# A decoder trunk on one core: the first mixer's input projection in another order

## The chip, the core and the metric

The kernel runs on one core of a Trainium2 chip. The metric is the device time of one execution in microseconds (us), as the median of several runs. All numbers are float32.

## The reference

The reference is a trunk of four residual layers on 256 tokens of width 1024. Only the first layer, the mixer, is touched:

```python
hn = rmsnorm(h, norm_mix_e[i])
proj = hn @ w_in_e[i]                              # 1024 -> 3 * 512
uv = jax.nn.gelu(proj[..., :2 * A_WIDTH])
u, v = uv[..., :A_WIDTH], uv[..., A_WIDTH:]
z = proj[..., 2 * A_WIDTH:]
a_out = chunked_sgu(u, v, ...)     # u * (w_spatial applied to rmsnorm(v), 8 heads, chunks of 128, plus a bias)
b_out = pool_mixer(z, ...)         # window means minus z, then w_pool per group, then a scale
h = h + jnp.concatenate([a_out, b_out], axis=-1) @ w_out_e[i]
```

After it come a dense SwiGLU layer, a convolution layer and a top-2-of-8 expert layer. The experts take most of the time.

## The kernel before

**Staging of weights.** Every large weight is cut into units of 128 x 2048 numbers (1 MB). The units are numbered in the order of their use: 0 to 5 are the input projection (two units for each 512 columns: rows 0 to 511 and rows 512 to 1023), 6 to 9 the output projection, 10 to 42 the dense layer, 43 to 54 the convolution layer, and then the experts. SyncE (SP) requests unit u into `raw` slot u mod 3 (line 302), once VectorE has split unit u - 3 (it waits on `lo_split`). Small tables are requested between the units from the same queue (lines 291 to 299).

**Splitting.** A float32 product is made of three fast ones. ScalarE (ACT) copies a unit, rounded, into `w_hi` (`split_unit`, line 414); VectorE (DVE) subtracts to get the rest, `w_lo` (line 745). TensorE (PE) then adds upper by upper, rest by upper and upper by rest. `w_hi` and `w_lo` are rings of six slots, so the split of unit u waits for `w_used` to reach u - 5. Each engine runs its own list of instructions in the order in which it is written, and `splits(n)` in a list means "split the units up to n - 1 here". Splits and the small work of the mixer thus share one queue on ScalarE and one on VectorE.

**The mixer on TensorE.** The products of units 0 and 1 (the direct branch u) go to banks 4 and 5, units 2 and 3 (v, the gate values) to banks 6 and 7, units 4 and 5 (z, the pooling branch) to banks 0 and 1, by `pair`. Then come `spatial(0)` (line 1369), the pooling products with the band matrices (lines 1381 to 1383), `spatial(1)`, the pool map (line 1390), and the output projection: unit 6 for the first 128 tokens, the transposes of the gated branch (`turn_gated`, line 1399), unit 6 for the other 128 tokens, unit 7 for all (`by_parts`, line 1237), and `pair([8, 9])` (lines 1219 to 1221).

**ScalarE meanwhile**, in this order: splits of units 3 to 5, the gelu of u (line 486), splits 6 and 7, the gelu of v (line 490), its squares (line 493) and the root (line 433), splits 8 and 9, the copy of z (line 498), the two copies of the pooled values (line 502), the scaled copies of the pool map (line 507), the copies of the transposed gated branch (line 512), then splits 10 to 13. Gelu and square root lie in different function tables of ScalarE; each change of table is an instruction of its own in the trace (ACT_TABLE_LOAD).

**VectorE meanwhile**: rests of units 3 to 7, the normalising of v (line 818), rests 8 and 9, `spatial_gate(0)` (line 825), the rests of the pool map (line 834), `spatial_gate(1)`, the rests of the gated branch (line 841), rests 10 and 11.

## Time and profile before

| | us |
|---|---|
| median of 3 runs | 1380.95 (1380.63 to 1381.04) |
| the profiled execution | 1379.41 |
| its span in the trace | 1377.6 |
| mean granted TensorE clock, as a share of full speed | 0.994 |
| TensorE busy | 1355.8 |
| VectorE busy | 1096.5 |
| ScalarE busy | 915.3 |

The profiled execution's own time is 1.54 us under the median, and its span is 1.8 us under its own time. A busy TensorE in the trace says that a matrix product was under way, not that each ran at its peak. Consecutive products overlap, so that the pace of a group is read from start to start and not from the duration of one product. In a timeline row the bracket at the end tells how long the engine was idle before and what it waited for.

### The profile page before, as it was taken

What the parts mean: (1) busy time and instruction counts of PE and PEld (TensorE: products, weight loads), DVE (VectorE), ACT (ScalarE), POOL (GpSimd) and SP (SyncE); (2) the same over time, 40 slices, a digit from 0 to 9 for tenths busy, and PEclk for the clock granted to TensorE, in tenths of its full rate; (3) what the DMA queues carried; (4) which work ended last, traced back from release to release, by engine and by line L of the source; (5) the groups of instructions that cost most, each with busy time, mean ns of one, the idle gap of its engine ahead of it and who ended that gap; (6) DMA issues with size and microseconds to landing.
All of it is one profiled execution on the core that took longest, in us unless ns stands there. A gap on an engine that the chain in (4) does not pass through costs nothing.

```text
span 1377.6 us, 18020 instructions
## 1 busy us (share of the span) xinstructions
PE 1355.8 (98%) x6303; PEld 1127.1 (82%) x6303; DVE 1096.5 (80%) x934; ACT 915.3 (66%) x829; POOL 94.4 (7%) x73
## 2 busy tenths in 40 slices
PE   9999999999999999999999999999999999999997
PEld 7888888888788888888888888888888888888885
DVE  5655444479769889889888988988898898889886
ACT  6653334468556778677777867777786777768675
POOL 1000000048000000000000000000000000000400
PEclk9999999999999999999999999999999999999999
DMA  9535555350268999999999999999999999999993
GB/s 344 211 134 195 193 192 194 132 214 5 89 238 332 366 376 360 399 381 349 409 380 373 361 398 380 348 398 385 373 368 393 376 357 391 388 367 380 358 395 159
DMA packets 62241, 428.45 MB, mean 311 GB/s; under 512 B 7041, under 2 KB 7425, under 8 KB 12290
## 3 DMA queue, kind: packets, MB, share of 16 engines
q1 hardware_dynamic: 58320, 414.35, 77.0%
q0 software_dynamic: 3600, 13.11, 2.9%
q10 hardware_dynamic: 290, 0.57, 0.1%
q8 instruction: 20, 0.33, 0.1%
q14 instruction: 11, 0.09, 0.0%
HBM read 420.14 MB, written 7.86 MB: 311 GB/s over the span
## 4 chain that ended last, share of the span: by engine, by line
PE 90%; DVE 6%; ACT 2%; DMA 1%; issue 0%; ACTq 0%; SPq 0%; DVEq 0%
PE bank L1219 25%; PE bank L1221 25%; PE bank L1220 25%; DVE bank L915 3%; PE bank L1698 3%; PE bank L1654 2%; PE bank L1237 2%; PE bank L1624 1%; PE bank L1623 1%; PE bank L1627 1%; DMA raw<-trunk_dram 1%; DVE w_lo L745 1%; ACT w_hi L414 1%; PE bank L1684 0%; PE bank L1675 0%; PE bank L1530 0%
## 5 line engine op out<-in xcount | busy, mean ns | idle before, releaser
L1184 DVE TENSOR_TENSOR w_lo<-raw,w_hi 128x2048 fp32r<-128x2048 f32 x192 | 428.9, 2285 | 38.4 <-ACT w_hi L701 38.3
L1219 PE MATMUL bank<-w_hi,xT_hi 128*128 128x512 f32 (+1 forms) x1144 | 448.2, 392 | 0.0
L1221 PE MATMUL bank<-w_hi,xT_lo 128*128 128x512 f32 (+1 forms) x1144 | 442.5, 387 | 0.0
L1220 PE MATMUL bank<-w_lo,xT_hi 128*128 128x512 f32 (+1 forms) x1144 | 442.2, 387 | 0.0
L701 ACT ACTIVATE w_hi<-raw 128x2048 fp32r<-128x2048 f32 x192 | 351.3, 1911 | 12.6 <-DMA raw<-experts_dram 12.6
L751 DVE TENSOR_TENSOR w_lo<-raw,w_hi 128x2048 fp32r<-128x2048 f32 x144 | 321.9, 2283 | 15.8 <-ACT w_hi L420 15.8
L420 ACT ACTIVATE w_hi<-raw 128x2048 fp32r<-128x2048 f32 x144 | 267.0, 1942 | 10.7 <-DMA raw<-experts_dram 8.7
L1221 PEld LDWEIGHTS bank<-w_hi,xT_lo 128*128 128x128 f32 x1144 | 214.9, 188 | 44.1
L1220 PEld LDWEIGHTS bank<-w_lo,xT_hi 128*128 128x128 f32 x1144 | 215.2, 188 | 41.6
L1219 PEld LDWEIGHTS bank<-w_hi,xT_hi 128*128 128x128 f32 x1144 | 215.0, 188 | 41.3
L1219 PE MATMUL bank<-w_hi,hT_hi 128*128 128x512 f32 x468 | 182.1, 389 | 0.0
L1220 PE MATMUL bank<-w_lo,hT_hi 128*128 128x512 f32 x468 | 182.1, 389 | 0.0
L1221 PE MATMUL bank<-w_hi,hT_lo 128*128 128x512 f32 x468 | 182.1, 389 | 0.0
L745 DVE TENSOR_TENSOR w_lo<-raw,w_hi 128x2048 fp32r<-128x2048 f32 x54 | 124.3, 2321 | 52.0 <-ACT w_hi L414 52.0
L414 ACT ACTIVATE w_hi<-raw 128x2048 fp32r<-128x2048 f32 x54 | 101.4, 1914 | 69.0 <-PE bank L1221 39.2
L693 ACT ACTIVATE act_tmp<-bank 128x512 f32<-128x512 f32 x32 | 19.1, 596 | 150.0 <-PE bank L1221 150.0
L1221 PEld LDWEIGHTS bank<-w_hi,hT_lo 128*128 128x128 f32 x468 | 87.8, 188 | 18.2
L1219 PEld LDWEIGHTS bank<-w_hi,hT_hi 128*128 128x128 f32 x468 | 87.9, 188 | 18.2
L1220 PEld LDWEIGHTS bank<-w_lo,hT_hi 128*128 128x128 f32 x468 | 87.9, 188 | 18.2
L1173 DVE TENSOR_TENSOR hT_lo<-bank,hT_hi 128x512 fp32r<-128x512 f32 x32 | 22.1, 691 | 47.1 <-ACT hT_hi L695 47.1
L389 POOL DMA_DIRECT2D y_rows<-y_out x7 | 3.9, 553 | 809.9 <-DVE rows_i L1125 809.9
L640 ACT ACTIVATE act_tmp<-bank 128x512 f32<-128x512 f32 x24 | 14.8, 616 | 56.1 <-PE bank L1221 56.1
(265 smaller groups left out, 1076.1 us busy)
## 6 DMA issues: line engine op xcount, KB each, us to landing
raw<-experts_dram SPq DMA_DIRECT2D x336, 1024.0 KB, 7.2
raw<-trunk_dram SPq DMA_DIRECT2D x54, 1024.0 KB, 5.0
y_rows<-y_out POOLq DMA_DIRECT2D x11, 512.0 KB, 4.7
raw<-trunk_dram SPq DMA_DIRECT2D x2, 512.0 KB, 7.3
xn_rows<-xn POOLq DMA_DIRECT2D x2, 512.0 KB, 3.1
out_dram<-raw SPq DMA_DIRECT2D x4, 256.0 KB, 2.4
raw<-bands_dram SPq DMA_DIRECT2D x1, 768.0 KB, 8.7
h<-x_in_dram ACTq DMA_DIRECT2D x1, 512.0 KB, 4.9
```

The source lines that it names most:

```text
L414: act.activation(w_hi[:, ring_slot(u), :], raw_at(raw_slot[u]), ACT.Copy).then_inc(hi_split, 1)
L420: act.activation(w_hi[:, ring_slot(TRUNK_UNITS + m), :], raw_at(m % RING), ACT.Copy).then_inc(hi_split, 1)
L701: act.activation(w_hi[:, ring_slot(TRUNK_UNITS + m), :], raw_at(s), ACT.Copy).then_inc(hi_split, 1)
L745: dve.tensor_tensor(w_lo[:, s, :], raw_at(raw_slot[u]), w_hi[:, s, :].bitcast(F32), ALU.subtract).then_inc(lo_split, 1)
L751: dve.tensor_tensor(w_lo[:, s, :], raw_at(m % RING), w_hi[:, s, :].bitcast(F32), ALU.subtract).then_inc(lo_split, 1)
L915: ins = dve.scalar_tensor_tensor(out=yc[:, c, :] if k == CONV_K - 1 else conv_acc[c], in0=xc[:, c, k:k + SEQ], scalar=w, in1=yc[:, c, :] i ...
L1184: dve.tensor_tensor(w_lo[:, s, :], raw_at(m % RING), w_hi[:, s, :].bitcast(F32), ALU.subtract).then_inc(lo_split, 1)
L1219: pe.matmul(dst, a_hi, b_hi, start=first, stop=False)
L1220: pe.matmul(dst, a_hi, b_lo, start=False, stop=False)
L1221: return pe.matmul(dst, a_lo, b_hi, start=False, stop=last)
L1237: last = pe.matmul(dst[:, 0:b.shape[2]], a[:, kt0 + k, toks], b[:, k, :], start=start and j == 0 and k == ks[0], stop=stop and j == len(re ...
L1698: last = pe.matmul(bank[3 + c][:, :], a[:, 0, (2 * q + f) * P:(2 * q + f + 1) * P], b[:, f, c * BLK:(c + 1) * BLK], start=False, stop=q == ...
```

## The change

The units of the input projection come in another order: v first (units 0 and 1, banks 4 and 5), z second (units 2 and 3, banks 6 and 7), u last (banks 0 and 1), and of u the rows 512 to 1023 (unit 4) before the rows 0 to 511 (unit 5). TensorE makes unit 4, then all pooling products, `spatial(0)` and `spatial(1)`, then unit 5 for the first 128 tokens, the pool map, and unit 5 for the other 128 tokens. Unit 6 is then made for all tokens in one go, and the transposes of the gated branch follow it. ScalarE gets the gelu, squares and root of v before the splits of units 6 and 7, the copy of z after them, a gelu on one column whose result is not used (it loads the table), and the two gelus of u later, each behind its half of unit 5. On VectorE the rests of units 6 and 7 move behind the normalising of v, `spatial_gate` waits for the gelu of its u too, and rest 10 moves ahead of the rests of the gated branch. SyncE requests the spatial weights and the gate's gain after unit 3, the bands after unit 4, the pool weights after unit 5, and the two other small tables just ahead of unit 16.

```diff
--- before.py
+++ after.py
@@ -215,7 +215,7 @@
         gelu_done, v_sq, v_root, v_normed = (sem(n) for n in ("gelu_done", "v_sq", "v_root", "v_normed"))
         z_copied, pooled, pool_copied, pool_mapped = (sem(n) for n in ("z_copied", "pooled", "pool_copied", "pool_mapped"))
         mixed, a_gated, a_turned = sem("mixed"), sem("a_gated"), sem("a_turned")
-        cat_hi, cat_lo, h_mixed = sem("cat_hi"), sem("cat_lo"), sem("h_mixed")
+        cat_hi, cat_lo, h_mixed, u_first = sem("cat_hi"), sem("cat_lo"), sem("h_mixed"), sem("u_first")
         ffn_first = sem("ffn_first")
         ffn_silu = [sem("ffn_silu0"), sem("ffn_silu1")]
         ffn_gated = [sem("ffn_gated0"), sem("ffn_gated1")]
@@ -288,16 +288,17 @@
                 sp.dma_start(raw_at(0)[:, cols], trunk[0, :, cols]).then_inc((half_in, landed[0])[half], 16)
             for u in range(1, RAW_EARLY):
                 sp.dma_start(raw_at(u), trunk[u, :, :]).then_inc(landed[u], 16)
-            sp.dma_start(wsp_sb, w_spatial).then_inc(wsp_in, 16)
-            sp.dma_start(gv_sb, sgu_norm.partition_broadcast(P)).then_inc(gv_in, 16)
-            sp.dma_start(par[:, C_W_DW:], channel[:, C_W_DW:]).then_inc(par_rest_in, 16)
-            sp.dma_start(con[:, K_BEFORE:], consts[:, K_BEFORE:]).then_inc(con_rest_in, 16)
             for u in range(RAW_EARLY, TRUNK_UNITS):
                 if u == RAW_EARLY + 1:
+                    sp.dma_start(gv_sb, sgu_norm.partition_broadcast(P)).then_inc(gv_in, 16)
+                    sp.dma_start(wsp_sb, w_spatial).then_inc(wsp_in, 16)
+                if u == RAW_EARLY + 2:
                     sp.dma_start(band_sb, bands).then_inc(band_in, 16)
-                if u == RAW_EARLY + 2:
+                if u == RAW_EARLY + 3:
                     sp.dma_start(wpool_sb, w_pool).then_inc(wpool_in, 16)
-
+                if u == U_FFN + 6:
+                    sp.dma_start(par[:, C_W_DW:], channel[:, C_W_DW:]).then_inc(par_rest_in, 16)
+                    sp.dma_start(con[:, K_BEFORE:], consts[:, K_BEFORE:]).then_inc(con_rest_in, 16)
                 wait(sp, lo_split, u - RAW_EARLY + 1)
                 sp.dma_start(raw_at(raw_slot[u]), trunk[u, :, :]).then_inc(landed[raw_slot[u]], 16)
 
@@ -483,30 +484,35 @@
             act.wait_ge(w_used, 2)
             act.wait_ge(norm_rstd_set[0], 1)
             for t in range(TT):
-                act.activation(u_sb[:, t, :], bank[4 + t][:, :], ACT.Gelu_apprx_tanh, scale=rstd(t)).then_inc(gelu_done, 1)
+                act.activation(v_sb[:, t, :], bank[4 + t][:, :], ACT.Gelu_apprx_tanh, scale=rstd(t)).then_inc(gelu_done, 1)
+            for t in range(TT):
+                act.wait_ge(gelu_done, 1 + t)
+                act.activation(gated[:, t, :], v_sb[:, t, :], ACT.Square, accum_out=sums[:, 3, t:t + 1]).then_inc(v_sq, 1)
+            root(sums[:, 5, :], sums[:, 3, :], BLK, v_sq, v_root)
             splits(8)
             act.wait_ge(w_used, 4)
             for t in range(TT):
-                act.activation(v_sb[:, t, :], bank[6 + t][:, :], ACT.Gelu_apprx_tanh, scale=rstd(t)).then_inc(gelu_done, 1)
-            for t in range(TT):
-                act.wait_ge(gelu_done, 3 + t)
-                act.activation(gated[:, t, :], v_sb[:, t, :], ACT.Square, accum_out=sums[:, 3, t:t + 1]).then_inc(v_sq, 1)
-            root(sums[:, 5, :], sums[:, 3, :], BLK, v_sq, v_root)
-            splits(10)
-            act.wait_ge(w_used, 6)
-            for t in range(TT):
-                act.activation(z_sb[:, t, :], bank[t][:, :], ACT.Copy, scale=rstd(t)).then_inc(z_copied, 1)
+                act.activation(z_sb[:, t, :], bank[6 + t][:, :], ACT.Copy, scale=rstd(t)).then_inc(z_copied, 1)
+            act.activation(sums[:, 1, 0:1], eps[:, 0:1], ACT.Gelu_apprx_tanh)
+            splits(9)
             act.wait_ge(v_sq, 2)
             for b in range(2):
                 act.wait_ge(pooled, b + 1)
                 act.activation(mixedT[:, 2 * b:2 * b + 2, :], bank[4 + b][:, :].rearrange("p (g s) -> p g s", g=2),
                                ACT.Copy).then_inc(pool_copied, 1)
+            splits(10)
+            act.wait_ge(u_first, 1)
+            act.activation(u_sb[:, 0, :], bank[0][:, :], ACT.Gelu_apprx_tanh, scale=rstd(0)).then_inc(gelu_done, 1)
+            act.wait_ge(w_used, 5)
             for b in range(2):
                 act.wait_ge(pool_mapped, b + 1)
                 for g in (2 * b, 2 * b + 1):
                     last = act.activation(xT_hi_k[:, 4 + g, :], bank[6 + b][:, (g % 2) * SEQ:(g % 2 + 1) * SEQ], ACT.Copy,
                                           scale=par[:, C_POOL_SCALE + g:C_POOL_SCALE + g + 1])
                 last.then_inc(cat_hi, 1)
+            act.wait_ge(w_used, 6)
+            act.activation(u_sb[:, 1, :], bank[1][:, :], ACT.Gelu_apprx_tanh, scale=rstd(1)).then_inc(gelu_done, 1)
+            splits(11)
             for b in range(2):
                 act.wait_ge(a_turned, b + 1)
                 act.activation(xT_hi[:, b * BLK:(b + 1) * BLK], bank[b][:, :], ACT.Copy).then_inc(cat_hi, 1)
@@ -810,7 +816,6 @@
             splits(RAW_EARLY)
             norm_rstd(0)
             splits(6)
-            splits(8)
             dve.wait_ge(v_root, 1)
             link(dve.reciprocal(sums[:, 7, :], sums[:, 5, :]))
             dve.wait_ge(gv_in, 16)
@@ -820,6 +825,7 @@
             splits(10)
             def spatial_gate(t):
                 dve.wait_ge(mixed, t + 1)
+                dve.wait_ge(gelu_done, 3 + t)
                 for hd in range(HEADS):
                     cols = slice(hd * HEAD_DIM, (hd + 1) * HEAD_DIM)
                     last = dve.scalar_tensor_tensor(out=u_sb[:, t, cols], in0=bank[2 + t][:, cols],
@@ -836,6 +842,7 @@
                                                     in1=xT_hi_k[:, 4 + g, :].bitcast(F32), op0=ALU.mult, op1=ALU.subtract)
                 last.then_inc(cat_lo, 1)
             spatial_gate(1)
+            splits(11)
             for b in range(2):
                 dve.wait_ge(cat_hi, 2 + b + 1)
                 dve.tensor_tensor(xT_lo[:, b * BLK:(b + 1) * BLK], bank[b][:, :], xT_hi[:, b * BLK:(b + 1) * BLK].bitcast(F32),
@@ -1360,7 +1367,6 @@
             rest_upper(1)
             upper_rest(1)
             pair([2, 3], bank[6:8])
-            pair([4, 5], bank[0:2])
             def spatial(t):
 
                 pe.wait_ge(v_normed, t + 1)
@@ -1369,11 +1375,12 @@
                     last = pe.matmul(bank[2 + t][:, cols], wsp_sb[:, hd, :], v_sb[:, t, cols], start=True, stop=True)
                 last.then_inc(mixed, 1)
 
-            pe.wait_ge(masked, 1)
-            spatial(0)
-
+            b_hi, b_lo = weights(ring_slot(4), 4, BLK)
+            by_parts(4, range(TT), bank[0:2], b_hi, b_lo, True, False,
+                     [("upper * upper", range(4), waits((hi_split, 5))), ("rest * upper", range(4), waits()),
+                      ("upper * rest", range(4), waits((lo_split, 5)))]).then_inc(w_used, 1)
             pe.wait_ge(z_copied, 2)
-            pe.wait_ge(gelu_done, 4)
+            pe.wait_ge(gelu_done, 2)
             pe.wait_ge(band_in, 16)
             for g in range(GROUPS):
                 chans = slice(g * P, (g + 1) * P)
@@ -1383,7 +1390,13 @@
                 last = pe.matmul(o[:, P:SEQ], z_sb[:, 1, chans], band_sb[:, g, 2 * P:3 * P], start=False, stop=True)
                 if g % 2 == 1:
                     last.then_inc(pooled, 1)
+            pe.wait_ge(masked, 1)
+            spatial(0)
             spatial(1)
+            b_hi, b_lo = weights(ring_slot(5), 4, BLK)
+            by_parts(0, [0], bank[0:1], b_hi, b_lo, False, True,
+                     [("upper * upper", range(4), waits((lo_split, 6))), ("rest * upper", range(4), waits()),
+                      ("upper * rest", range(4), waits())]).then_inc(u_first, 1)
             pe.wait_ge(wpool_in, 16)
             for g in range(GROUPS):
                 pe.wait_ge(pool_copied, g // 2 + 1)
@@ -1391,6 +1404,10 @@
                                  start=True, stop=True)
                 if g % 2 == 1:
                     last.then_inc(pool_mapped, 1)
+            by_parts(0, [1], bank[1:2], b_hi, b_lo, False, True,
+                     [("upper * upper", range(4), waits()), ("rest * upper", range(4), waits()),
+                      ("upper * rest", range(4), waits())]).then_inc(w_used, 1)
+
             def turn_gated():
 
                 pe.wait_ge(a_gated, 2)
@@ -1403,13 +1420,10 @@
 
 
             b_hi, b_lo = weights(ring_slot(U_OUT), 4, BLK)
-            by_parts(4, [0], bank[4:5], b_hi, b_lo, True, False,
+            by_parts(4, range(TT), bank[4:6], b_hi, b_lo, True, False,
                      [("upper * upper", range(4), waits((cat_hi, 2), (lo_split, U_OUT + 1))), ("upper * rest", range(4), waits()),
-                      ("rest * upper", range(4), waits((cat_lo, 2)))])
+                      ("rest * upper", range(4), waits((cat_lo, 2)))]).then_inc(w_used, 1)
             turn_gated()
-            by_parts(4, [1], bank[5:6], b_hi, b_lo, True, False,
-                     [("upper * upper", range(4), waits()), ("upper * rest", range(4), waits()),
-                      ("rest * upper", range(4), waits())]).then_inc(w_used, 1)
             b_hi, b_lo = weights(ring_slot(U_OUT + 1), 4, BLK)
             by_parts(0, range(TT), bank[4:6], b_hi, b_lo, False, True,
                      [("upper * upper", range(4), waits((cat_hi, 4), (lo_split, U_OUT + 2))), ("upper * rest", range(4), waits()),
@@ -1847,7 +1861,8 @@
     f32 = np.float32
 
     trunk = np.empty((TRUNK_UNITS, P, UNIT), f32)
-    trunk[U_IN:U_OUT] = col_units(a["w_in_e"][0], BLK, 2).reshape(-1, P, UNIT)
+    w_in = col_units(a["w_in_e"][0], BLK, 2)
+    trunk[U_IN:U_OUT] = w_in[1, 0], w_in[1, 1], w_in[2, 0], w_in[2, 1], w_in[0, 1], w_in[0, 0]
     w_out = col_units(a["w_out_e"][0], BLK, 2)
     trunk[U_OUT:U_FFN] = w_out[0, 1], w_out[0, 0], w_out[1, 0], w_out[1, 1]
     whole = (FFN_BLOCKS - 1) * BLK
```

## Rows read from the trace of the kernel before

**Rows 1.** The page: span and TensorE (busy us, share of the span, instructions).
```profile
span 1377.6 us, 18020 instructions
...
PE 1355.8 (98%) x6303; PEld 1127.1 (82%) x6303; DVE 1096.5 (80%) x934; ACT 915.3 (66%) x829; POOL 94.4 (7%) x73
```

**Rows 2.** Timeline of TensorE in the mixer (start us, us, what).
```profile
21.24 0.39 PE L1219 MATMUL bank<-w_hi,xT_hi 128*128 128x512 f32 x1
...
43.00 1.89 PE L1369 MATMUL bank<-raw 128*128 128x64 f32 x16
46.07 0.49 PE L1381 MATMUL bank<-raw 128*128 128x128 f32 x2 [1.18 <-ACT raw L498]
...
48.85 1.90 PE L1369 MATMUL bank<-raw 128*128 128x64 f32 x16
50.58 1.95 PE L1390 MATMUL bank<-gated,raw 128*128 128x256 f32 x8
53.46 1.20 PE L1237 MATMUL bank<-w_hi,xT_hi 128*128 128x512 f32 x4 [0.93 <-ACT xT_hi L507]
...
56.33 1.03 PE L1399 MATMUL bank<-con,raw 128*128 128x128 f32 x8
57.12 1.17 PE L1237 MATMUL bank<-w_hi,xT_hi 128*128 128x512 f32 x4
...
59.95 1.98 PE L1237 MATMUL bank<-w_hi,xT_hi 128*128 128x512 f32 x8
...
65.39 0.39 PE L1219 MATMUL bank<-w_hi,xT_hi 128*128 128x512 f32 x1
```

**Rows 3.** Timeline of ScalarE in the mixer.
```profile
25.24 1.92 ACT L414 ACTIVATE w_hi<-raw 128x2048 fp32r<-128x2048 f32 x1 [2.83 <-DMA raw<-trunk_dram]
28.38 1.92 ACT L414 ACTIVATE w_hi<-raw 128x2048 fp32r<-128x2048 f32 x1 [1.22 <-DMA raw<-trunk_dram]
30.31 1.28 ACT L486 ACT_TABLE_LOAD   x1
31.61 1.27 ACT L486 ACTIVATE raw<-bank,small 128x512 f32<-128x512 f32 x2
...
37.19 1.25 ACT L490 ACTIVATE raw<-bank,small 128x512 f32<-128x512 f32 x2
...
41.17 3.70 ACT L414 ACTIVATE w_hi<-raw 128x2048 fp32r<-128x2048 f32 x2
44.77 1.24 ACT L498 ACTIVATE raw<-bank,small 128x512 f32<-128x512 f32 x2
...
56.97 1.08 ACT L512 ACTIVATE xT_hi<-bank 128x512 fp32r<-128x512 f32 x2 [3.56 <-PE bank L1399]
```

**Rows 4.** Line 302, 10 to 100 us: from request to landing.
```profile
DMA to landing us min/median/max: 4.6/5.1/7.7
```

**Rows 5.** SyncE's timeline: a request of one unit of 1 MB.
```profile
18.50 0.33 SPq L302 DMA_DIRECT2D raw<-trunk_dram  x1
```

**Rows 6.** Windows in the mixer (last columns: PEclk, DMA share, GB/s).
```profile
20.00:25.00 5.00, 5.00 (x24) 4.14 (x23) 3.10 (x3) 2.40 (x3) 2.52 (x2) 1.00 1.01 413
25.00:30.00 5.00, 5.00 (x24) 4.14 (x23) 2.29 (x1) 3.54 (x2) 0.00 (x0) 1.00 0.84 316
```

**Rows 7.** Timeline of VectorE in the mixer.
```profile
47.52 1.62 DVE L825 SCALAR_TENSOR_TENSOR raw<-bank,par,raw 128x64 f32<-128x64 f32 x8
```

**Rows 8.** Timeline of VectorE in the dense layer.
```profile
90.77 0.75 DVE L872 SCALAR_TENSOR_TENSOR gated<-bank,small,act_tmp 128x512 f32<-128x512 f32 x1
```

**Rows 9.** Timeline of TensorE in the dense layer.
```profile
95.26 0.60 PE L1431 MATMUL bank<-con,gated 128*128 128x128 f32 x4
```

**Rows 10.** Windows around TensorE's stops (columns: us, PE, PEld, DVE, ACT, POOL, then PEclk).
```profile
370.00:374.00 4.00, 2.56 (x17) 1.87 (x15) 3.30 (x6) 3.06 (x6) 0.00 (x0) 1.00 0.02 4
400.00:404.60 4.60, 2.27 (x17) 1.94 (x16) 2.97 (x13) 4.22 (x7) 0.53 (x1) 0.97 0.01 4
404.60:411.10 6.50, 6.39 (x30) 6.39 (x31) 5.15 (x10) 5.52 (x4) 0.53 (x1) 0.50 0.51 176
```

## Prediction

> **What bounds the kernel now.** I read the page first. TensorE is busy for 1355.8 of 1377.6 us [rows 1], so the time is its work plus its stops; later work on it starts sooner or later by whatever the mixer gains or loses. The question is therefore when TensorE leaves the mixer: when the first product of unit 8 starts, at 65.39 before [rows 2]. The second view is TensorE's timeline there. It has two stops: 1.18 us ahead of the pooling products, until ScalarE has copied z, and 0.93 us ahead of the output projection, until ScalarE has made the pool map's upper parts [rows 2]. Both are stops behind ScalarE, and the third view, its timeline, shows why: z is copied at 44.77, right after the splits of units 8 and 9 [rows 3], though its products were done near 43.0. The reader is to see that ScalarE is in turn held by landings: the splits of units 4 and 5 (25.24 and 28.38) both waited for their transfers [rows 3].
>
> 0.2% of the time, 2.8 us, is about what a measurement of this kernel can tell from no change. All stops of TensorE in the mixer together are 2.1 us in this trace, so removing them wholly would still be within it.
>
> **TensorE's work.** No product is added or removed. The 96 products of units 2 to 5 take 43.00 - 21.24 = 21.76 us, 0.2267 each [rows 2]. The order is new: units 2 and 3 (48 products) end at 32.12, unit 4 (24) at 21.24 + 72 x 0.2267 = 37.56. Unit 4's parts are needed from 32.1 on, and it landed by 25.24 [rows 3], so nothing holds it. At 37.56 TensorE stands before the pooling products, which need v's gelus and z's copies.
>
> **When z is copied.** ScalarE's list decides. After the split of unit 5, which starts when it lands (call this L), come:
> - that split and a table load, until the gelu starts: 31.61 - 28.38 = 3.23 [rows 3];
> - gelus of v, squares, the second table load, the root: 41.17 - 37.19 = 3.98, the same chain as before [rows 3];
> - the splits of units 6 and 7: 44.77 - 41.17 = 3.60;
> - z's two copies, to the first pooling product: 46.07 - 44.77 = 1.30 [rows 2, 3].
>
> Together 12.11. Before, splits 6 and 7 parted the two gelu pairs, and splits 8 and 9 stood between root and z. Now splits 6 and 7 stand there, and these units land in time: unit 7 is requested when rest 4 is made, near 27.6, its split comes near L + 9.0.
>
> **When unit 5 lands.** It landed at 28.38, 7.7 after its request (the longest of this stretch [rows 4]), so it was requested at about 20.7. Four small tables ahead of unit 3 are gone (two come after it, two much later), and the bands stand behind unit 4, the pool weights behind unit 5. Two bounds. Fastest: 20.7 + 4.6, the shortest landing [rows 4], is 25.3. Slowest: unit 4 is requested at 18.50 as before [rows 5], since units 0 to 2 are ahead of every edit; it lands after the median 5.1 at 23.6, and bands and unit 5 (0.79 + 1.05 MB) follow at 316 GB/s, the rate of 25 to 30 us [rows 6]: 29.4. I take the middle: unit 4 at 23.1 to 23.6, then 1.84 MB at 413 GB/s [rows 6], 4.45 us, so L = 27.5 to 28.0, taken 27.7. Removing 1.1 MB from the front of the queue thus moves unit 5 by only 0.7 us: unit 4 can't land before its own request plus its own latency, and the queue partly runs dry ahead of it.
>
> So pooling starts at 27.7 + 12.11 = 39.81, 2.25 us after TensorE was ready. That is more than the stop it replaces.
>
> **From there to unit 8**, start to start:
> - pooling 48.85 - 46.07 = 2.78, two spatial products 2 x 1.73 = 3.46 (50.58 - 48.85) [rows 2];
> - unit 5, first tokens, 12 products: 59.95 - 57.12 = 2.83; the pool map, 8 pieces at 0.225, 1.80; unit 5, other tokens, 2.83 [rows 2];
> - unit 6, all tokens: 65.39 - 59.95 = 5.44;
> - the transposes of the gated branch. Before, 12 products of unit 6 covered ScalarE's copies of them. Now unit 7 follows at once and needs both copies. They ended 56.97 + 1.08 = 58.05, 1.72 after the transposes began at 56.33 [rows 2, 3]; with 0.06 for the signal, 1.78, of which only 0.79 is work (57.12 - 56.33): a new stop of 1.0;
> - unit 7, 5.44.
>
> The sum is 26.36, so unit 8 starts at 39.81 + 26.36 = 66.17 against 65.39: **0.8 us later**.
>
> **What I cost at nothing, and its cover.** The pool map's upper parts, the old second stop, took 53.46 - 50.58 = 2.88 from the map's start [rows 2]; now 1.80 + 2.83 = 4.63 lies between, so this stop goes. On ScalarE the unused gelu (a load of 1.28 [rows 3] and a short column), split 8, two copies and split 9 end near L + 18.5 = 46.2, while the first gelu of u can start only near 48.9. If it came late, spatial_gate(0) would be late, then the rests of the pool map behind it on VectorE; these are needed only after two thirds of unit 6, over 5 us on. The gate of the second tokens waits for a gelu that starts near 53.7, takes 0.7, then 1.62 for itself [rows 7]: done by 56.1, needed near 59.0. Rest 10 ahead of the gated rests ends near 58.6, before the copies. A third load, back to square root, appears in the next norm: 1.3 us later for splits 14 and 15 and the first silu. Its gate product ended at 91.52 and the transposes that need it began at 95.26 [rows 8, 9], so 3.7 us cover it. The spatial weights now land near 20; GpSimd's mask and v's gain are needed 10 us later and more. The two tables ahead of unit 16 are two requests on a queue that then waits for VectorE.
>
> **A rule against the change.** The table loads here are 1.28 each, and the gelu starts 1.30 after the split ended [rows 3]; that is in the sum. The Trainium skill, "ScalarE: Activation LUTs", What ACT_TABLE_LOAD costs, puts every switch of set at about 2.66 us, load and drain together, and asks to group by set; by it, two switches on the path to z would make the forecast some 2.7 us longer (an estimate from that page). The trace disagrees at this very instruction.
>
> **The sum.** The profiled execution took 1379.41; with 0.8 more, 1380.2. The median of the runs stood 1.54 above it, so the forecast is 1380.95 + 0.8 = **1381.7 us**, no change that can be told. Bounds of the same case: with L = 25.3 TensorE would not wait at all for z, unit 8 starts at about 37.6 + 26.4 = 64.0, 1.4 earlier: 1379.5. With L = 29.4 it is 29.4 + 12.11 + 26.36 = 67.9, 2.5 later: 1383.5. Chance of this case 0.80.
>
> **Rivals.**
> - Both old stops vanish and nothing takes their place: 2.1 us less, 1378.8. For it: the old second stop surely goes, and ScalarE has room late in the mixer. Against it: the copies behind the transposes have no cover left in the new order, and L would have to be 2 us lower than the queue allows. Chance 0.06; about half of it would measure as faster by over 0.2%.
> - TensorE's clock falls. The stop of 2.25 ahead of pooling is longer than any before. Between 400 and 404.6 TensorE was busy for only 2.27 us with small products, and then ran for 6.5 us at a granted clock of 0.50, the 1.2 GHz level; a stretch busy for 2.56 of 4.0 us was followed by none [rows 10]. One such stretch costs half of 6.5, 3.25 us. It decides if L is near or over 28.4 (stop of 3 us). Place: pooling, 38 to 46 us. Time: 1381.7 + 3.25 = 1385.0, slower. Against it: full products run until 37.6. Chance 0.10.
> - Each of the two switches of table on the path costs one more load's worth, 1.3, when gelu, squares and root stand close: z is 2.6 later, 1384.3, slower. This is the page's rule in the rows' terms. Both loads of the trace speak against it. Chance 0.01.
> - The stretch at half clock near 404 [rows 10] shifts or doubles since everything arrives a little later: 3.25 either way, 1378.5 or 1385.0. The runs before agree within 0.4 us, which speaks against it. Chance 0.03, half of it slower.
>
> **Numbers.** Faster by over 0.2% 0.03; within 0.2% 0.85; slower 0.12. The range of 1378.6 to 1383.6 holds the first case with its bounds and the first rival, and leaves out the others.
>
> **What would show it.** In the new trace: pooling's first product near 39.8 with a stop of some 2.1 behind ScalarE's copy of z (right); no stop ahead of unit 6; a stop of 0.8 to 1.0 behind line 512's copies ahead of unit 7, missing if the copies are quicker than I think; the split of unit 5 near 27.7 (the weakest number); unit 8's first product near 66.2; granted clock 1.00 throughout the mixer; the dense layer without a new stop. The forecast is wrong if unit 8 starts before 64 or after 68, or if the time moved elsewhere.

## The result, and the profile after

| | us |
|---|---|
| changed kernel, median of 20 runs | 1383.64 (1380.45 to 1385.95) |
| kernel before, median of 20 runs | 1380.21 (1378.51 to 1384.36) |
| ratio | 1.0023, 95% interval 1.0015 to 1.0031 |
| span of the profiled execution, before and after | 1377.6 and 1381.0 |

By the ratio the change made the kernel slower by 3.2 us (0.23% of 1380.21); the two medians differ by 3.4. The forecast was 0.8 us slower, with "within 0.2%" as the likeliest case. The measured ratio lies just outside that bound, though its interval reaches below it.

TensorE's timeline of the changed kernel answers to [rows 2]. Columns: start, us, engine, line, operation, and in brackets the idle time before it and what ended it.

```profile
32.23 1.98 PE L1244 MATMUL bank<-w_hi,xT_hi 128*128 128x512 f32 x8
...
41.22 0.49 PE L1388 MATMUL bank<-raw 128*128 128x128 f32 x2 [3.39 <-ACT raw L495]
...
45.63 3.68 PE L1375 MATMUL bank<-raw 128*128 128x64 f32 x32
49.12 1.17 PE L1244 MATMUL bank<-w_hi,xT_hi 128*128 128x512 f32 x4
...
51.96 1.89 PE L1403 MATMUL bank<-gated,raw 128*128 128x256 f32 x8
53.50 1.28 PE L1244 MATMUL bank<-w_hi,xT_hi 128*128 128x512 f32 x4
...
56.44 1.98 PE L1244 MATMUL bank<-w_hi,xT_hi 128*128 128x512 f32 x8
...
61.88 1.03 PE L1416 MATMUL bank<-con,raw 128*128 128x128 f32 x8
63.66 2.11 PE L1244 MATMUL bank<-w_hi,xT_hi 128*128 128x512 f32 x8 [0.74 <-ACT xT_hi L518]
...
69.23 0.39 PE L1226 MATMUL bank<-w_hi,xT_hi 128*128 128x512 f32 x1
```

Three things are to be seen. Unit 8 starts at 69.23 and not at 65.39: 3.84 us later, which is more than the whole difference of the spans, 3.4. The stop ahead of pooling is 3.39, still behind ScalarE's copy of z (now line 495). And pooling, 2.78 before, runs from 41.22 to 45.63: 4.41. The old stop ahead of the output projection is gone, and a stop of 0.74 stands ahead of unit 7, behind the copies of the transposes.

The windows of the same kernel tell why pooling is slow. Columns: the stretch, and the busy time (and instructions) of PE, PEld, DVE, ACT and POOL in it; the last three are the granted clock, the share of the DMA engines and GB/s.

```profile
41.00:42.00 1.00, 0.78 (x7) 0.78 (x8) 1.00 (x1) 0.98 (x2) 0.00 (x0) 1.00 0.59 66
42.00:43.00 1.00, 1.00 (x7) 1.00 (x6) 0.75 (x1) 0.99 (x3) 0.00 (x0) 0.52 0.73 287
...
44.00:45.00 1.00, 1.00 (x7) 1.00 (x6) 0.48 (x1) 0.97 (x2) 0.00 (x0) 0.50 1.00 410
...
46.00:47.00 1.00, 1.00 (x11) 1.00 (x11) 0.81 (x1) 1.00 (x2) 0.00 (x0) 1.00 1.09 442
```

After the stop TensorE is granted 0.50 of full speed, the 1.2 GHz level, from about 42 to 45.5 us.

ScalarE's timeline answers to [rows 3]: units 4 and 5, the load and gelu of v, the load for the root, units 6 and 7, z, the third load.

```profile
24.72 1.92 ACT L415 ACTIVATE w_hi<-raw 128x2048 fp32r<-128x2048 f32 x1 [2.26 <-DMA raw<-trunk_dram]
29.09 1.92 ACT L415 ACTIVATE w_hi<-raw 128x2048 fp32r<-128x2048 f32 x1 [2.46 <-DMA raw<-trunk_dram]
31.03 1.28 ACT L487 ACT_TABLE_LOAD   x1
32.32 1.27 ACT L487 ACTIVATE raw<-bank,small 128x512 f32<-128x512 f32 x2
...
34.83 1.28 ACT L434 ACT_TABLE_LOAD   x1
...
36.33 3.69 ACT L415 ACTIVATE w_hi<-raw 128x2048 fp32r<-128x2048 f32 x2
39.93 1.24 ACT L495 ACTIVATE raw<-bank,small 128x512 f32<-128x512 f32 x2
41.19 1.28 ACT L496 ACT_TABLE_LOAD   x1
```

SyncE requested units 4 and 5 here:

```profile
18.39 0.33 SPq L303 DMA_DIRECT2D raw<-trunk_dram  x1
20.59 0.33 SPq L303 DMA_DIRECT2D raw<-trunk_dram  x1
```

Unit 5's split starts at 29.09, 0.7 later than before, although 0.6 MB of tables that stood ahead of it are gone. From there to pooling's first product are 12.13 us. The two landings show where the 0.7 come from. Unit 4's split starts 0.52 earlier than before (24.72, 25.24), but unit 5's follows it after 4.37 us and not after 3.14: between the two units stand now the bands (0.79 MB), and before only the pool weights (0.26 MB). Both gaps are what the bytes take at 417 to 421 GB/s (1.31 MB in 3.14 us, 1.84 MB in 4.37 us).

### The profile page after: what moved, and what is told of

Same layout as the page of the kernel before. It is cut to its first block, busy times and chain, and to the rows that moved or that the text cites. A ratio compares the mean times of both kernels' runs of the same rounds, so it can differ in the third digit from the quotient of the medians.

```text
span 1381.0 us, 18026 instructions
## 1 busy us (share of the span) xinstructions
PE 1356.9 (98%) x6303; PEld 1128.6 (82%) x6303; DVE 1096.7 (79%) x934; ACT 918.7 (67%) x832; POOL 90.4 (7%) x73
## 4 chain that ended last, share of the span: by engine, by line
PE 91%; DVE 6%; ACT 2%; DMA 1%; issue 1%; ACTq 0%; SPq 0%; DVEq 0%
PE bank L1226 25%; PE bank L1228 25%; PE bank L1227 25%; DVE bank L922 3%; PE bank L1712 3%; PE bank L1244 2%; PE bank L1668 2%; PE bank L1637 1%; PE bank L1638 1%; PE bank L1641 1%; DVE w_lo L751 1%; DMA raw<-trunk_dram 1%; PE bank L1698 0%; PE bank L1689 0%; PE bank L1445 0%
## 5 line engine op out<-in xcount | busy, mean ns | idle before, releaser
L1226 PE MATMUL bank<-w_hi,xT_hi 128*128 128x512 f32 (+1 forms) x1128 | 442.0, 392 | 0.0
L1228 PE MATMUL bank<-w_hi,xT_lo 128*128 128x512 f32 (+1 forms) x1128 | 436.3, 387 | 0.0
L1227 PE MATMUL bank<-w_lo,xT_hi 128*128 128x512 f32 (+1 forms) x1128 | 436.0, 386 | 0.0
L421 ACT ACTIVATE w_hi<-raw 128x2048 fp32r<-128x2048 f32 x144 | 267.4, 1942 | 13.1 <-DMA raw<-experts_dram 11.4
L1228 PEld LDWEIGHTS bank<-w_hi,xT_lo 128*128 128x128 f32 x1128 | 211.8, 188 | 43.5
L1227 PEld LDWEIGHTS bank<-w_lo,xT_hi 128*128 128x128 f32 x1128 | 212.2, 188 | 41.0
L1226 PEld LDWEIGHTS bank<-w_hi,xT_hi 128*128 128x128 f32 x1128 | 212.2, 188 | 40.8
L646 ACT ACTIVATE act_tmp<-bank 128x512 f32<-128x512 f32 x24 | 14.8, 616 | 54.6 <-PE bank L1228 54.6
```

The lines of the kernel that those rows point to most:

```text
L421: act.activation(w_hi[:, ring_slot(TRUNK_UNITS + m), :], raw_at(m % RING), ACT.Copy).then_inc(hi_split, 1)
L1226: pe.matmul(dst, a_hi, b_hi, start=first, stop=False)
L1227: pe.matmul(dst, a_hi, b_lo, start=False, stop=False)
L1228: return pe.matmul(dst, a_lo, b_hi, start=False, stop=last)
```

## The experiments

All ratios are to the kernel before on the same chip, with 5 rounds each (3 for the tenth). Their intervals are about 0.0012 wide to either side, 1.6 us, so what a part is worth is read from the traces, and the ratio only checks the sign. Each trace is one execution, and "began late" marks those of the second kind of start (last section). Two places are compared: the start of unit 2's products (T) and that of unit 8 (both in TensorE's timeline). Unit 8 minus T is 44.15 before (65.39 - 21.24) and 47.88 in the changed kernel (69.23 - 21.35).

**1. The old table requests in the changed kernel.**

```diff
+            sp.dma_start(wsp_sb, w_spatial).then_inc(wsp_in, 16)
+            sp.dma_start(gv_sb, sgu_norm.partition_broadcast(P)).then_inc(gv_in, 16)
+            sp.dma_start(par[:, C_W_DW:], channel[:, C_W_DW:]).then_inc(par_rest_in, 16)
+            sp.dma_start(con[:, K_BEFORE:], consts[:, K_BEFORE:]).then_inc(con_rest_in, 16)
             for u in range(RAW_EARLY, TRUNK_UNITS):
```

(and bands and pool weights each one unit earlier)

> The changed kernel with its table requests put back where they were before (all four ahead of unit 3, bands after unit 3, pool weights after unit 4). Theory (unit 5's landing sets the stop ahead of pooling, and moving the tables made it land later, 29.09 against 28.38): unit 5 lands near 28.4, pooling starts near 40.5, a stop of about 2.7 instead of 3.39; if the granted clock then stays at 1.00, pooling takes 2.8 again, so 0.7 to 2.3 us less than the changed kernel, ratio to the kernel before 1.0005 to 1.002. Rival (only the order of ScalarE's work matters, the tables are neutral): stop 3.4 and pooling 4.4 as in the changed kernel, ratio 1.0025.

```profile
40.37 0.49 PE L1387 MATMUL bank<-raw 128*128 128x128 f32 x2 [2.67 <-ACT raw L494]
...
43.15 3.68 PE L1374 MATMUL bank<-raw 128*128 128x64 f32 x32
...
66.75 0.39 PE L1225 MATMUL bank<-w_hi,xT_hi 128*128 128x512 f32 x1
```

Ratio 1.0020 (1.0004 to 1.0035). Unit 5's split starts 7.18 us after its request (28.23 - 21.05) where the changed kernel has 8.50 (29.09 - 20.59). The stop is 2.67, pooling takes 2.78 (43.15 - 40.37), and unit 8 starts 45.68 after T: 2.2 less than in the changed kernel. In these two traces, then, three fifths of the loss against the kernel before (2.2 of 3.7) come with the table requests: 0.6 by the landing and 1.6 by the clock. The landing moved as the theory said. How often the clock stays up in this variant is open: the traced execution was the fastest of its twelve (1379.43, median 1381.68), and the ratios 1.0020 and 1.0023 do not tell the two kernels apart.

**2. Gain, spatial weights and bands behind unit 5.**

```diff
-                if u == RAW_EARLY + 1:
+                if u == RAW_EARLY + 3:
                     sp.dma_start(gv_sb, sgu_norm.partition_broadcast(P)).then_inc(gv_in, 16)
                     sp.dma_start(wsp_sb, w_spatial).then_inc(wsp_in, 16)
-                if u == RAW_EARLY + 2:
                     sp.dma_start(band_sb, bands).then_inc(band_in, 16)
-                if u == RAW_EARLY + 3:
```

> The changed kernel with gain, spatial weights and bands requested behind unit 5 instead of behind units 3 and 4. Theory of landings: unit 4 is alone in the queue and lands near 23.1 to 23.5, unit 5 near 25.5 to 26; pooling starts 12.1 later, near 37.8, with a stop under 0.3 us and no fall of the clock: 4.5 to 5 us less than the changed kernel, ratio to the kernel before about 0.999. Rival (a fresh transfer needs over 6 us from its request whatever is ahead of it): unit 5 near 28 to 29, stop about 3, ratio 1.002.

```profile
26.08 1.92 ACT L413 ACTIVATE w_hi<-raw 128x2048 fp32r<-128x2048 f32 x1 [4.22 <-DMA raw<-trunk_dram]
28.54 1.92 ACT L413 ACTIVATE w_hi<-raw 128x2048 fp32r<-128x2048 f32 x1 [0.54 <-DMA raw<-trunk_dram]
...
36.52 1.93 ACT L413 ACTIVATE w_hi<-raw 128x2048 fp32r<-128x2048 f32 x1 [0.65 <-DMA raw<-trunk_dram]
39.00 1.91 ACT L413 ACTIVATE w_hi<-raw 128x2048 fp32r<-128x2048 f32 x1 [0.56 <-DMA raw<-trunk_dram]
40.81 1.25 ACT L493 ACTIVATE raw<-bank,small 128x512 f32<-128x512 f32 x2
```

My theory missed, and the rival's numbers came: unit 5 at 28.54, a stop of 3.22, and unit 4, with nothing queued ahead of it, split 6.07 us after its request, not 4.6 to 5.1. The ratio, 1.0012 (1.0000 to 1.0023), lies between the two. This execution began late. Unit 5 did come sooner, 6.3 us after T in place of 7.7 (28.54 - 22.24, 29.09 - 21.35). But the tables now delay units 6 and 7, and ScalarE waits 0.65 and 0.56 for them ahead of z, in a chain that was not held there before. Pooling ran at half clock throughout and took 5.28, so that unit 8 starts 49.06 after T. That is 1.2 more than in the changed kernel's first trace and 0.6 less than in its second one (49.61, the twelfth run), which began late as this one did.

**3. The copy of z ahead of the splits of units 6 and 7.**

```diff
-            splits(8)
             act.wait_ge(w_used, 4)
             for t in range(TT):
                 act.activation(z_sb[:, t, :], ...).then_inc(z_copied, 1)
+            splits(8)
```

> The changed kernel with ScalarE's copy of z ahead of the splits of units 6 and 7. Theory (the 3.6 us of these two splits stand in the chain from unit 5's landing to z): z is copied near 37.6 and pooling starts near 37.8 with a stop near 0.1 and the clock at 1.00; unit 8 starts near 64.1, some 5 us earlier than in the changed kernel (69.2), and the ratio to the kernel before is about 0.999. Rival (later work pays it back: splits 6 and 7 come 1.3 later, v's normalising, u's gelus): the stop moves to unit 6 or to the gates, and under 2 us are won.

```profile
39.04 0.49 PE L1388 MATMUL bank<-raw 128*128 128x128 f32 x2 [0.25 <-ACT raw L494]
...
41.82 3.68 PE L1375 MATMUL bank<-raw 128*128 128x64 f32 x32
...
65.44 0.39 PE L1226 MATMUL bank<-w_hi,xT_hi 128*128 128x512 f32 x1
```

Ratio 0.9987 (0.9976 to 0.9998): with the 3.69 of two splits taken out of the chain, the change becomes a small gain. The stop ahead of pooling is 0.25, pooling takes 2.78, and unit 8 starts 43.28 after T, 4.6 less than in the changed kernel and 0.9 less than before. This execution too began late; against the changed kernel's late one (49.61) it is 6.3 less. The two ratios, 0.9987 and 1.0023, are 5.0 us apart. This names the cause most directly: once unit 5 lands late, it is these two splits, between its landing and z, that make the stop.

**4. The stop filled with work.**

```diff
+            for _ in range(14):
+                pe.matmul(bank[2][:, :], xT_hi_k[:, 0, 0:P], xT_hi[:, 0:BLK], start=True, stop=True)
             pe.wait_ge(z_copied, 2)
```

> The changed kernel with 14 extra products of 128x512 into a bank that is not in use yet, right ahead of the wait for z (about 3.2 us of work in a stop of 3.4). Theory (pooling took 4.4 instead of 2.8 since the granted clock fell to 0.50 after the stop): the clock stays at 1.00, pooling takes 2.8, unit 8 starts 1.6 us earlier, ratio to the kernel before about 1.0012. Rival (pooling is slow for another reason, say its operands): it takes 4.4 still, ratio 1.0025.

```profile
37.17 3.33 PE L1383 MATMUL bank<-xT_hi 128*128 128x512 f32 x14
40.73 0.49 PE L1390 MATMUL bank<-raw 128*128 128x128 f32 x2 [0.23 <-ACT raw L495]
...
43.51 3.68 PE L1375 MATMUL bank<-raw 128*128 128x64 f32 x32
...
67.13 0.39 PE L1226 MATMUL bank<-w_hi,xT_hi 128*128 128x512 f32 x1
```

Pooling takes 2.78, the clock stays at 1.00 and unit 8 starts 46.43 after T, 1.45 less than in the changed kernel. So pooling's 4.41 was the clock and not its operands. The ratio, 1.0025 (1.0010 to 1.0040), does not show this gain. The traced execution was the fastest of its eleven (1379.88, median 1382.19), and where the gain went in the others stays open; that the filling is in the way whenever z comes early is a guess.

**5. The new table requests in the old order.** The kernel before with lines 291 to 299 as in the change.

> The kernel before with the changed kernel's table requests, nothing else. Theory (these requests leave the transfer queue partly dry and put tables between units 3, 4 and 5): counted from the moment at which TensorE has made units 0 to 3, unit 5 lands 0.6 to 0.7 us later than in the kernel before. In the old order unit 5's split is needed by v's gelu only through units 6 and 7, so the copy of z comes 0 to 0.7 later, and the ratio to the kernel before is 1.000 to 1.0005. Rival (moving the tables is what made the change slow by itself): z 2 us or more later, ratio 1.0015 or more.

```profile
44.83 1.97 PE L1370 MATMUL bank<-raw 128*128 128x64 f32 x16 [0.71 <-DVE raw L819]
48.49 0.49 PE L1382 MATMUL bank<-raw 128*128 128x128 f32 x2 [1.70 <-ACT raw L499]
```

Ratio 0.9992 (0.9981 to 1.0002): by themselves the new requests cost nothing that can be measured. Its trace shows more. The stop ahead of pooling is 1.70, one of 0.71 appears ahead of spatial(0), behind v's normalising, and unit 8 starts 45.76 after T, 1.6 later than before. It began late, and how much of the 1.6 is the start and how much the requests is open. What the ratio does say is that the requests alone are not the loss of 3.2 us: that needs the new order, where unit 5's split is the head of the chain to z.

**6. Unit 6 in two parts, the transposes between them.**

```diff
-            by_parts(4, range(TT), bank[4:6], b_hi, b_lo, True, False,
+            by_parts(4, [0], bank[4:5], b_hi, b_lo, True, False,
...
             turn_gated()
+            by_parts(4, [1], bank[5:6], b_hi, b_lo, True, False,
```

> The changed kernel with unit 6 again in two parts and the transposes of the gated branch between them, as before. Theory (12 products cover ScalarE's two copies): the stop of 0.74 ahead of unit 7 is gone, from the transposes' start to unit 7 there are 3.6 us of which 0.8 and 2.83 are work, unit 8 starts 0.9 to 1.0 us earlier against the start of the mixer; the stop ahead of pooling stays at 3 to 3.5. Rival (the gate of the second tokens is then late, since the transposes come 2.6 earlier): a stop appears ahead of the transposes instead and nothing is won.

Ratio 1.0023 (1.0013 to 1.0033), the same as the change. In the trace the stop ahead of unit 7 is gone, as expected. This execution began late and had a stop of 4.10 ahead of pooling and 5.2 us of pooling, so its equal is the changed kernel's late one (4.23, 5.16): there unit 8 starts 49.61 after T, here 48.54, and the 1.0 expected is won. The ratio does not show it.

**7. Old table requests, z first, divided unit 6.**

> The changed kernel with the old table requests, the copy of z ahead of the splits of units 6 and 7, and unit 6 in two parts around the transposes. Theory: no stop ahead of pooling, none ahead of unit 6, none ahead of unit 7; counted from the end of units 0 to 3, unit 8 starts 2.0 to 2.3 us earlier than in the kernel before and 5.5 to 6 earlier than in the changed one, ratio to the kernel before about 0.9983. Rival (something on VectorE or in a landing comes late in the denser schedule): a stop of over 0.5 us appears and the ratio is 0.999 or more.

```profile
37.50 0.38 PE L1387 MATMUL bank<-raw 128*128 128x128 f32 x2
...
51.37 1.19 PE L1243 MATMUL bank<-w_hi,xT_hi 128*128 128x512 f32 x4 [0.21 <-ACT xT_hi L509]
...
54.76 1.20 PE L1243 MATMUL bank<-w_hi,xT_lo 128*128 128x512 f32 x4 [1.28 <-DVE xT_lo L839]
56.30 1.09 PE L1415 MATMUL bank<-con,raw 128*128 128x128 f32 x8 [0.34 <-DVE raw L830]
...
65.40 0.39 PE L1225 MATMUL bank<-w_hi,xT_hi 128*128 128x512 f32 x1
```

Ratio 0.9986 (0.9973 to 0.9998). The rival is what the trace shows: no stop ahead of pooling, but 1.28 inside unit 6, behind the rests of the pool map on VectorE, and 0.34 ahead of the transposes. With unit 6 divided its rest products come after 8 products and not after 16, so these rests are wanted 1.8 us sooner. Unit 8 starts 44.36 after T, nothing won on the kernel before. The ratio is nearer to my theory; the traced execution took 1380.69, 1.6 above the median of its kernel.

**8. The same with gain, weights and bands behind unit 5.**

> As the run with the old requests, z first and the divided unit 6, but with gain, spatial weights and bands requested behind unit 5. With z first the landings of units 6 and 7, which these requests delay, no longer stand ahead of pooling. Theory: no stop of 0.3 us or more ahead of pooling, the same mixer as the other within 0.5 us, ratio about 0.9985. Rival (v's normalising or the mask of the spatial weights is late, as gain and weights land near 29): a stop ahead of the spatial products, ratio 0.9995 or more.

```profile
32.21 1.98 PE L1242 MATMUL bank<-w_hi,xT_hi 128*128 128x512 f32 x8
...
40.33 3.68 PE L1373 MATMUL bank<-raw 128*128 128x64 f32 x32
...
53.86 1.05 PE L1414 MATMUL bank<-con,raw 128*128 128x128 f32 x8
...
62.94 0.39 PE L1224 MATMUL bank<-w_hi,xT_hi 128*128 128x512 f32 x1
```

No stop at all from 20 to 63 us. Unit 8 starts 41.61 after T, 2.5 less than before and 6.3 less than in the changed kernel. Ratio 0.9963 (0.9949 to 0.9976) from 7 runs. With z first, late units 6 and 7 no longer matter, and unit 5 comes early enough (27.08) that no wait for VectorE is left on TensorE.

**9. The changed requests, z first, divided unit 6.**

> The changed kernel with z first and the divided unit 6, its table requests as they are. Theory: no stop ahead of pooling beyond 0.3, none ahead of unit 7 beyond 0.3, granted clock 1.00 in the mixer; unit 8 starts about 5.5 us earlier against units 0 and 1 than in the changed kernel and 2.0 earlier than in the kernel before; ratio 0.998. Rival (the rests of the pool map come late, as in the run with the old requests, where they cost 1.3): ratio 0.999.

A miss: ratio 1.0001 (0.9990 to 1.0013). Stops of 0.53, 0.42, 1.29 and 0.34, of the same kind as in the seventh. From the third run this one differs only in the divided unit 6, and unit 8 starts 45.36 after T in place of 43.28. VectorE was late because it had waited 2.94 us for the split of unit 9, which landed late; in the eighth run that wait was 1.42. So with z first, dividing unit 6 pays only if the landings up to unit 9 leave VectorE ahead.

**10. Unit 4 alone in the queue.**

```diff
                 wait(sp, lo_split, u - RAW_EARLY + 1)
+                if u == RAW_EARLY + 2:
+                    sp.wait_ge(landed[1], 16 * 2)
```

> The best version so far (late tables, z first, divided unit 6), in which SyncE also waits for unit 4's landing before it requests unit 5, so that unit 4 is the only transfer in flight. There unit 4's split starts 6.1 us after its request although nothing is queued ahead of it, where I had put 4.6 to 5.1. Theory (a unit shares the engines with the requests behind it, and so lands later than alone): unit 4 now lands 4.6 to 5.0 after its request, unit 5 4.7 to 6 after its own. Rival (a request into a queue that has run dry takes 6 us anyway): unit 4 still 6.0 or more after its request. In both cases unit 5 lands 1 to 3 us later than in the run without the wait.

The packets of 20 to 26.5 us in 40 equal slices; the request is made at 20.08:

```profile
DMA  0000009900004999898979899801010101000000
GB/s 0 0 0 0 0 0 454 403 0 0 0 0 202 454 454 403 353 454 353 454 302 454 353 504 403 353 0 51 0 50 0 50 0 50 0 0 0 0 0 0
...
q8 instruction: 1, 0.02, 1.8%
```

My theory fell, and so did a plain rule of 6 us for a queue that has run dry. Unit 4 was alone and was still split 6.19 us after its request (26.27 - 20.08), as the rival said; but unit 5, requested after it had landed, took 4.99. The rows show where unit 4's time went: the bulk has moved by 24.4, and then single packets follow, one here and one there, up to 25.6. One instruction load falls into the window, 0.02 MB that took 1.8% of 16 engines x 6.5 us, 1.9 us of one engine. All fourteen traces have one such load between 19 and 23 us, while unit 4 is on its way, and no other from 14 to 33 us; unit 4 took 5.7 to 6.9 us in each of them. That the load held one of the unit's sixteen shares back is the likeliest reading, and it is argued, not shown: there is no run without it. The Trainium skill, "DMA: Bandwidth & Descriptors", Why a DMA increments its semaphore by 16 and not by 1, says that the engines of one transfer finish independently and that only the full 16 means landed, which fits a transfer held up by one of them. Ratio 0.9997 (0.9987 to 1.0007).

**11 and 12. The best version and the changed kernel on one chip.**

> The best version (late tables, z first, divided unit 6) once more, beside the changed kernel on the same chip. Its ratio to the kernel before was 0.9963, while its mixer accounts for 2.5 us (unit 8 at 62.94 against 65.39), 0.9982. If the mixer is all there is, the ratio is 0.997 to 0.999 now and the first value was partly scatter; if something later in the kernel gains too, it is 0.9965 or less again. No stop of 0.3 us in the mixer in either case.

> The changed kernel, unaltered, on the same chip as the best version. Theory: ratio to the kernel before 1.0015 to 1.003; the stop ahead of pooling 3.3 to 4.2 us, longer where the first requests come later; pooling at a granted clock of 0.50 for 1.5 to 2.5 us of lost time; unit 8 about 6 us later than in the best version. Rival (the fall of the clock in the traced execution was chance): clock 1.00 in pooling, which takes 2.8.

The best version measured 0.9982 (0.9969 to 0.9995), 1377.53 us in the median against 1379.57, again without a stop in the mixer (unit 8 at 62.93, 41.90 after T). Its mixer accounts for 0.9982; the 0.9963 of the eighth run was in part scatter. The changed kernel measured 1.0027 (1.0016 to 1.0038). Here are the windows of its trace:

```profile
41.00:42.00 1.00, 0.00 (x0) 0.00 (x0) 1.00 (x1) 1.00 (x2) 0.00 (x0) 0.59 0.00 0
...
43.00:44.00 1.00, 1.00 (x4) 1.00 (x5) 1.00 (x1) 1.00 (x1) 0.00 (x0) 0.50 0.43 98
...
46.00:47.00 1.00, 1.00 (x7) 1.00 (x7) 0.71 (x1) 0.74 (x2) 0.00 (x0) 0.50 1.10 442
```

The stop was 4.23 and the clock was already at 0.50 before pooling began, at 42.99; pooling took 5.16. So the clock fell in a second execution too. Unit 8 starts 49.61 after T, 7.7 later than in the best version, where I had expected about 6; this execution began late and was the slowest of its twelve (1385.34, median 1383.25).

**The traces beside each other**, grouped by what is requested between units 4 and 5: the pool weights in the old requests, the bands in the changed ones, nothing in the late ones. Times in us: T, the split's start of units 4 and 5 after their requests, the gap between these two splits, the stop ahead of pooling, pooling, and unit 8 after T.

| run | between | start | T | unit 4 | unit 5 | gap | stop | pooling | unit 8 |
|---|---|---|---|---|---|---|---|---|---|
| before | pool weights | early | 21.24 | 6.74 | 7.68 | 3.14 | 1.18 | 2.78 | 44.15 |
| 1 | pool weights | early | 21.07 | 6.26 | 7.18 | 3.12 | 2.67 | 2.78 | 45.68 |
| 7 | pool weights | early | 21.04 | 6.90 | 7.84 | 3.14 | none | 2.67 | 44.36 |
| changed | bands | early | 21.35 | 6.33 | 8.50 | 4.37 | 3.39 | 4.41 | 47.88 |
| 12 (changed again) | bands | late | 22.15 | 6.57 | 8.73 | 4.36 | 4.23 | 5.16 | 49.61 |
| 3 | bands | late | 22.16 | 6.22 | 8.38 | 4.36 | 0.25 | 2.78 | 43.28 |
| 4 | bands | early | 20.70 | 5.73 | 7.93 | 4.40 | filled | 2.78 | 46.43 |
| 5 | bands | late | 22.06 | 6.53 | 8.73 | 4.40 | 1.70 | 2.79 | 45.76 |
| 6 | bands | late | 22.06 | 6.45 | 8.61 | 4.36 | 4.10 | 5.21 | 48.54 |
| 9 | bands | early | 20.81 | 6.43 | 8.63 | 4.40 | 0.53 | 2.78 | 45.36 |
| 2 | nothing | late | 22.24 | 6.07 | 6.32 | 2.46 | 3.22 | 5.28 | 49.06 |
| 8 | nothing | early | 21.33 | 6.08 | 6.35 | 2.47 | none | 2.68 | 41.61 |
| 11 | nothing | early | 21.03 | 6.22 | 6.47 | 2.45 | none | 2.68 | 41.90 |

The gap follows the bytes between the two units, whatever else a run changed: 3.1 with the pool weights, 4.4 with the bands and 2.5 with nothing. (The tenth run, where unit 5 waits for unit 4's landing, is left out.)

## Where the prediction was right, and which step failed

**TensorE's path.** The mechanism was right: ScalarE's chain from unit 5's landing to z, with the splits of units 6 and 7 in it, makes a stop ahead of pooling that is longer than the one it replaces. The size was not. The sum for unit 8 was 66.17; it was 69.23. By its own terms: unit 5's landing +1.39 (27.7 against 29.09), ScalarE's chain +0.02 (12.11, 12.13), pooling +1.63 (2.78, 4.41), all else +0.02, in which the pool map took 1.54 and not 1.80 and the changes of product shape some 0.1 each. The new stop ahead of unit 7 was right: 1.78 from the first transpose to unit 7, as computed (61.88 to 63.66). The second old stop went, the third table load was covered (the dense layer has no new stop), and the chain behind z held to 0.02.

**The step that failed is unit 5's landing**, and in it unit 4's: "it lands after the median 5.1 at 23.6". It landed at 24.72, 6.33 after its request, and the 4.45 us from unit 4 to unit 5 were right (4.37). The tenth run shows that unit 4 needs 6.2 even when it is alone. Before, the backlog in the queue hid this, but the number stood in the rows: the same unit was requested at 18.50 and split at 25.24 [rows 3, 5], 6.74 after its request. I had the bound for it (29.4, price 2.5), but took the middle of two short latencies, from a view over 10 to 100 us, instead of the row of the very unit. So unit 5, forecast 0.7 sooner than before, came 0.7 later.

**The rival of the clock came true**, in size between nothing and its 3.25: 1.63 in the first trace, and in the twelfth run 5.16 - 2.78 = 2.4. The forecast itself had this term at nothing. I had given it 0.10, "if L is near or over 28.4", and L was. The two are one cause: had I taken 29.1 for L, the stop of 3.4 would have put the clock in the forecast, 1380.95 + 2.2 + 1.6, about 1384.7. The measured ratio on the 1380.95 shown before is 1384.1; I forecast 1381.7 with 1383.6 as the upper end, so by that count the range ended 0.5 short. That the median of 1383.64 lies at its edge owes something to the kernel before having measured 1380.21 here: that is luck. The likeliest case, within 0.2% with a chance of 0.85, was missed narrowly. The three runs of the kernel before agreed within 0.4 us, which the prediction holds against its last rival; the twenty runs here span 5.9.

**The table loads.** The rival of one more load's worth for each switch is ruled out: loads of 1.28 and the next instruction 1.29 after the load began (31.03 to 32.32, 34.83 to 36.12, 41.19 to 42.48).

**The stretch at half clock near 404** neither vanished nor doubled. Between 340 and 440 us the shortfall from the full clock, summed over windows of 1 us, is 6.8 us in both traces, so it has no part in their difference. (In the other traces it is 3.4 to 8.5.)

## What to carry to other kernels

When a product is moved behind less work on the critical engine, count the whole in-order queue that feeds it from the last landing on, and put the copy that the critical engine waits for ahead of splits that only later work needs: that move was worth 4.6 us between the first traces and 5.0 by the ratios, more than the change had lost. Requests that look unneeded early can be what fills a transfer queue while it waits for slots; moved between the units that count, they delay them by their own bytes (0.79 MB, 1.9 us of the gap). The longer stops of TensorE (3.2 us and more here) cost a second time, 1.6 to 2.5 us of half clock in the pooling behind them, so a stop is priced with the work that follows it. And for the latency of a transfer, take the row of that very transfer before a median over others.

## What was not expected of the hardware

- **The granted clock after a stop.** Stops of 1.18 and 2.67 us left it at 1.00; after stops of 3.22, 3.39, 4.10 and 4.23 it was at 0.50, for 3.4 to 6.8 us. Filled with 14 products, the same wait left it at 1.00.
- **Less carried, and a later landing.** In the windows of 12 to 22 us (last column GB/s) the transfers of the kernel before and of the changed one ran at these rates:

```profile
12.00:22.00 10.00, 10.00 (x46) 8.27 (x45) 8.81 (x17) 9.00 (x10) 5.67 (x2) 1.00 1.03 413
```

```profile
12.00:22.00 10.00, 10.00 (x45) 8.26 (x44) 8.73 (x16) 9.02 (x10) 1.88 (x2) 1.00 0.90 316
```

  413 against 316 GB/s over 10 us are 1.0 MB less carried, while 0.6 MB less stood ahead of unit 5. The bytes taken from the front did not bring unit 4 below 5.7 us after its request in any trace, and the 0.79 MB put behind it lengthened the gap to unit 5.
- **Two kinds of start.** In 6 of the 12 experiments' traces TensorE's first transposes took 3.4 to 3.7 us and not 1.97, and unit 3 was requested at 14.5 to 14.8 and not at 13.1 to 13.3. The changed kernel shows both kinds, in its first trace and in the twelfth run, and there T is 0.8 later, unit 5 comes 8.7 after T in place of 7.7, and unit 8 49.61 in place of 47.88. What makes the difference is open. The line is from the third run:

```profile
6.20 3.45 PE L1319 MATMUL bank<-con,h 128*128 128x128 f32 x16 [1.21 <-DMA con<-consts_dram]
```

- **GpSimd's mask of the spatial weights** took 5.30 us at 16.33 in the kernel before and 1.39 at 20.12 in the changed one; the other traces have 1.1 to 2.3. The profile calls spans of this engine rough, no one waited for it, and the cause is open.
